# Expert weight loads: one load and its wait moved ahead of the loop that issues the others

**Profiler page.** How to read it: one execution, slowest core, us unless ns; L and a number is a source line. 1 busy time by engine, 2 the same in 40 slices (tenths; PEclk the granted TensorE clock), 3 DMA queues, 4 the chain that set the end, 5 groups by cost and what they waited for, 6 DMA issues and landing times.

```text
span 603.4 us, 7932 instructions
## 1 busy us (share of the span) xinstructions
PE 519.4 (86%) x3060; PEld 345.5 (57%) x3060; DVE 266.1 (44%) x434; ACT 159.1 (26%) x312; POOL 150.3 (25%) x129
## 2 busy tenths in 40 slices
PE   4999899999999977998942799999979897886792
PEld 3787676667667644886941455555545454442430
DVE  3200286779656655004352286534333323325067
ACT  4221445545545443114310011111111101111032
POOL 3434354546213120341001032221211111211000
PEclk9999999999999998899555899999998988888797
DMA  6432313941112115389924398999999999999613
GB/s 229 155 103 73 103 44 107 312 109 36 59 47 71 36 42 238 113 322 376 390 123 172 157 354 328 418 414 417 417 415 415 416 414 418 417 417 405 255 77 139
DMA packets 53239, 144.12 MB, mean 239 GB/s; under 512 B 11014, under 2 KB 27414, under 8 KB 45008
## 3 DMA queue, kind: packets, MB, share of 16 engines
q1 hardware_dynamic: 48160, 134.40, 58.2%
q0 software_dynamic: 5040, 9.18, 4.2%
HBM read 135.45 MB, written 16.27 MB: 251 GB/s over the span
## 4 chain that ended last, share of the span: by engine, by line
PE 39%; DMA 10%; DVE 6%; issue 5%; ACT 1%; DVEq 0%; POOLq 0%
PE bank L1401 16%; DMA gate_w<-in_w_gate 8%; PE bank L1428 7%; PE bank L1389 2%; PE bank L1197 2%; PE bank L1345 2%; PE bank L1199 2%; PE bank L1198 2%; DMA xe<-h_rows,idx_all 1%; PE bank L1414 1%; PE bank L1403 1%; PE bank L1337 1%; DVE hx L1159 1%; DVE xeT L1011 0%; DVE xeT L1015 0%
## 5 line engine op out<-in xcount | busy, mean ns | idle before, releaser
L1401 PE MATMUL bank<-gate_w,xeT 128*64 128x256 f32 x512 | 132.5, 418 | 25.5 <-issue 22.6
L1403 PE MATMUL bank<-up_w,xeT 128*64 128x256 f32 x512 | 132.8, 418 | 0.0
L479 POOL TENSOR_TENSOR w_lo<-raw,w_hi 128x1024 fp32r<-128x1024 f32 x32 | 80.6, 2521 | 130.5 <-ACT w_hi L587 130.5
L1401 PEld LDWEIGHTS bank<-gate_w,xeT 128*64 128x64 f32 x512 | 74.6, 151 | 65.2 <-issue 37.1
L1403 PEld LDWEIGHTS bank<-up_w,xeT 128*64 128x64 f32 x512 | 74.5, 151 | 0.0
L1024 DVE TENSOR_TENSOR silu_hid<-silu_hid,bank 64x256 f32<-64x256 f32 x32 | 13.5, 423 | 116.9 <-ACT silu_hid L710 116.8
L1428 PE MATMUL bank<-down_w,hidT 128*64 128x512 f32 x256 | 62.9, 612 | 1.8 <-issue 1.8
L710 ACT ACTIVATE silu_hid<-bank 64x256 f32<-64x256 f32 x32 | 12.0, 375 | 165.6 <-PE bank L1403 165.6
L1197 PE MATMUL bank<-xT_hi,w_hi 128*128 128x512 f32 x128 | 53.6, 418 | 0.8 <-ACT values L606 0.8
L587 ACT ACTIVATE w_hi<-raw 128x1024 fp32r<-128x1024 f32 x32 | 33.8, 1058 | 64.7 <-PE bank L1199 47.8
L1199 PE MATMUL bank<-xT_lo,w_hi 128*128 128x512 f32 x128 | 50.7, 396 | 0.0
(11 more groups left out here) (165 smaller groups left out, 810.0 us busy)
## 6 DMA issues: line engine op xcount, KB each, us to landing
gate_w<-in_w_gate SPq DMA_DIRECT2D x32, 1024.0 KB, 25.0
up_w<-in_w_up SPq DMA_DIRECT2D x32, 1024.0 KB, 24.2
down_w<-in_w_down SPq DMA_DIRECT2D x32, 1024.0 KB, 23.6
raw<-in_w_in SPq DMA_DIRECT2D x24, 512.0 KB, 3.9
expert_rows<-xe SPq DMA_DIRECT2D x1, 4096.0 KB, 15.0
raw<-in_w_out SPq DMA_DIRECT2D x8, 512.0 KB, 3.4
hx<-in_x SPq DMA_DIRECT2D x4, 512.0 KB, 5.2
h_rows<-hx SPq DMA_DIRECT2D x4, 512.0 KB, 10.8
```

The costliest lines, as they stand in the source:

```text
L479: nc.gpsimd.tensor_tensor(w_lo[:, slot, :], raw[:, slot, :], w_hi[:, slot, :].bitcast(F32), ALU.subtract).then_inc(s_lo, 1)
L1401: nc.tensor.matmul(GATE[h], xeT[:, m % 2, c, half(h)], gate_w[r][:, c, :], start=(c == 0), stop=(c == KD - 1))
L1403: mm = nc.tensor.matmul(UP[h], xeT[:, m % 2, c, half(h)], up_w[r][:, c, :], start=(c == 0), stop=(c == KD - 1))
```

**Timings so far.**

| | before |
|---|---|
| time, median of 3 executions | 595.97 us (588.47 to 605.16) |
| time of the profiled execution | 605.16 us |
| span of the profiled execution | 603.4 us |
| TensorE busy | 519.4 us, 86% |
| VectorE busy | 266.1 us, 44% |
| moved by DMA | 144.12 MB, mean 239 GB/s |
| loads of gate_w, up_w, down_w | 32 each, 1024 KB; issue to landing 25.0, 24.2, 23.6 us (median) |
| first product of expert 0 starts | 329.98 us |

**Task.**

```python
mix = hybrid_mixer(x, w_in, w_out, rel_bias)            # (512, 1024)
h = layer_norm(ALPHA * x + mix, ln1_g, ln1_b)
...
for g in range(N_GROUPS):                               # 4 groups of 8 experts
    cw = (combine * group_mask[..., g:g + 1]).astype(x.dtype)
    hid = silu(einsum('bsd,edf->bsef', h, w_gate[g])) * einsum('bsd,edf->bsef', h, w_up[g])
    y = y + einsum('bsef,efd->bsd', hid * cw[..., None], w_down[g])
out = layer_norm(ALPHA * h + y, ln2_g, ln2_b)
```

**Change tried.** The last load of slot 6 (down_w of expert 6) and the wait for s_scaled ahead of it are issued right behind the other two loads of expert 6, ahead of the loop over experts 7 to 31. Before, they stood in that loop, behind the loads of expert 9 (RING + 2). SyncE executes its instructions in order.

```diff
             expert_matrix(6, 6, 0)
             expert_matrix(6, 6, 1)
+            sp.wait_ge(s_scaled, T)
+            expert_matrix(6, 6, 2)
             for e in range(RING, E):
                 sp.wait_ge(s_gu, e - RING + 1)
                 expert_matrix(e % RING, e, 0)
                 expert_matrix(e % RING, e, 1)
                 sp.wait_ge(s_dn, e - RING + 1)
                 expert_matrix(e % RING, e, 2)
-                if e == RING + 2:
-                    sp.wait_ge(s_scaled, T)
-                    expert_matrix(6, 6, 2)
```

**Effect.** Change in run time: +4.2%.

| | before | changed |
|---|---|---|
| time, median of 4 executions each | 592.22 us (585.47 to 605.16) | 611.59 us (608.45 to 617.11) |
| ratio | | 1.042, 95% interval 1.031 to 1.054 |
| profiled execution: time, span | 605.16, 603.4 us | 615.01, 613.3 us |
| TensorE busy | 519.4 us, 86% | 511.7 us, 83% |
| moved by DMA | 144.12 MB | 144.12 MB |

The account below looks back on a forecast made before the run. The prediction took the full DMA engines moving weight bytes, not TensorE, to bound the expert stage. It added 22.6 us (9.4 MB / 417 GB/s) to 596.0 us for 618.6 us, predicting 618 us, range 609 to 628 us.

Parts of the forecast that it names:

- the weight bytes and not TensorE set when the last experts run: Expert stage, 375 to 550 us: DMA engines full at 417 to 418 GB/s, TensorE has gaps, so weight bytes set the last experts.
- The landing of expert 29's up weights at 542.4 us: End of expert stage: issued at 518.17 us plus median 24.2 us to landing, against expert 29's first product at 542.96 us.
- the loads waited only because SyncE issues in order: SyncE's queue: the wait moves ahead of nine loads of experts 7 to 9 that did not need it, 9.4 MB.
- the signal SyncE waits for (VectorE's last read of shift) would come no earlier and no later: Wait for s_scaled: SyncE stands from about 317 us to the same 370.4 us, VectorE using only experts already loaded.
- a debt of 9.4 MB at 417 GB/s: Expert stage: nine loads issued only after the wait, DMA without spare time later, so all landings behind come 22.6 us later.
- slack hidden in the backlog: Rival, DMA backlog: TensorE's surplus of loaded experts absorbs three loads' worth, some 8 us remain, 604 us; within 2%, chance 0.05.
- The level: Whole kernel: forecast time built on a starting time of 596.0 us plus 22.6 us, predicted as 618 us.
- The tail behind it is the same: End of kernel, behind expert 29: nothing gives the delay back, expert 29 starts 22.6 us later and what follows is unchanged.

**Why the prediction was right, and where it was off.**

The main cause of the outcome: the change makes SyncE stand 52.9 us instead of 10.5 us at a wait that only one load needs, with nine loads of 1.05 MB behind it. The DMA engines lie at 73 instead of 250 GB/s for 53 us, which leaves 9.4 MB for a stage in which they are already full at 416 GB/s to its end. Expert 29, the last but two, starts 22.4 us later after the end of routing, and the kernel takes 611.59 us, where the median before is 592.22 us over all executions and 586.97 us over those that the ratio is taken from (ratio 1.042, 1.031 to 1.054; in a second measurement 1.038, 1.034 to 1.043).

1. That the weight bytes and not TensorE set when the last experts run: right. With three, six and nine loads of 1.05 MB held back behind the wait (one, two and three experts) the start of expert 29 moved by 7.9, 14.9 and 22.4 us, about 2.4 us for each MB. A kernel bound by TensorE would have taken up at least the first three, since TensorE did not wait for weights at experts 7 and 8 in the kernels with one and with two experts held back: it first waited at expert 14 and at expert 10, in the kernel before at expert 17 and in the changed one at expert 7. The reading that this step was taken from is weaker than it looked. The landing of expert 29's up weights at 542.4 us was worked out with a median, and TensorE's start on that expert in the kernel before, at 542.96 us, follows its other work without a gap. Its last wait for weights there was 1.81 us long and stood ahead of expert 28, at 534.24 us. That the two times agree to 0.6 us is in part luck.

2. That the loads waited only because SyncE issues in order: right. With the same order of loads but no wait (a kernel that leaves out the scaling by gain and the adding of shift), expert 29 started 4.0 us earlier than before and the kernel took 589.48 us, where the kernel before took 591.15 us beside it. With the wait and its load issued by ScalarE and the whole computation kept, the 22 us were gained back, at 592.79 us.

3. That the signal SyncE waits for (VectorE's last read of shift) would come no earlier and no later: right, 52.7 us after the end of routing against 52.8 us before. VectorE's four rounds need experts 0 to 4 alone, which were loaded.

4. That a debt of 9.4 MB at 417 GB/s makes 22.6 us: right, 22.4 us at the start of expert 29. With the nine loads behind the wait cut to a sixteenth (the rest of those weights left out), the wait still 53.0 us long and the DMA engines as idle, 2.9 us remained. So neither the wait nor the idle engines cost time, only the bytes left over. The 0.6 MB that the cut loads still moved are 1.4 us of it; the rest was not looked into. The Trainium skill ("HBM Reference", section "Specifications (TRN2)") has about 425 GB/s for a core streaming alone, bounded by its 16 DMA engines, and about 358 GB/s as its share with both cores of a pair at work. The trace agrees with the first within 2%, at 416 to 418 GB/s on one core. An estimate with that page's 425 GB/s would be 22.2 us.

5. That slack hidden in the backlog might absorb three loads' worth, leaving some 8 us and 604 us: this rival did not occur. Its price was also wrong: three loads are 7.5 us of the 22.6 us, so some 15 us and 611 us would be left, inside the range of 609 to 628 us; 604 us takes six loads absorbed. TensorE's surplus of loaded experts was real before (it ran without a gap from 375 to 400 us), but it is the same bytes counted again: the surplus was used up at expert 17 in the kernel before and at expert 7 in the changed one, well ahead of expert 29.

6. The level: off. The sum started from 596.0 us, the median of three executions spread over 17 us, and came to 618; with 592.2 us, the median of four, it would have been 614.8 us. The traces show two places where executions of one and the same instruction stream differ. One is the router. Windows of 5 us each (length, then busy time of TensorE, its weight loads, VectorE, ScalarE and GpSimd, the granted clock, DMA share, GB/s), before,

```profile
290.00:295.00 5.00, 5.00 (x25) 5.00 (x26) 0.65 (x1) 0.60 (x1) 0.00 (x0) 0.50 0.98 328
295.00:300.00 5.00, 5.00 (x26) 5.00 (x26) 0.68 (x3) 0.62 (x2) 0.00 (x0) 0.50 1.03 422
300.00:305.00 5.00, 5.00 (x26) 5.00 (x25) 0.15 (x2) 1.26 (x1) 0.00 (x0) 0.50 1.01 408
```

and changed:

```profile
287.00:292.00 5.00, 4.45 (x38) 4.26 (x38) 3.20 (x8) 2.27 (x6) 0.00 (x0) 1.00 1.02 391
292.00:297.00 5.00, 5.00 (x48) 5.00 (x47) 1.39 (x3) 2.38 (x3) 0.00 (x0) 1.00 1.00 343
```

At a granted clock of 0.50 (1.2 GHz) the same products take from 289 to 306 us, at 1.00 (2.4 GHz) from 289 to 298 us: the 8 us by which routing ends later in the profiled execution of before (316.38 against 308.43 us). TensorE ran the same instructions ahead of them in both. The changed code comes after this, and the kernel without the wait shows the slow form too (routing ends at 315.94 us), so the change is not its cause; what is, stays open.

7. "The tail behind it is the same": not quite. From the start of expert 29 to the end of the span it was 60.4 us before, 55.8 and 56.0 us in the changed kernel, 59.2 us with one expert held back, 57.8 us with ScalarE's queue, and 50.2 to 50.7 us in the kernels with two experts held back, without the wait, and with the nine loads cut. Much of it lies at the branch ahead of the last two experts, where the program decides at run time whether further passes are needed. In the kernel before, TensorE's last down product ahead of the branch ended at 555.9 us and expert 30 began so:

```profile
561.16 0.66 PE L1401 MATMUL bank<-gate_w,xeT 128*64 128x256 f32 x1 [5.29 <-issue]
```

and with the nine loads cut, behind a product that ended at 545.9 us:

```profile
546.72 0.40 PE L1410 MATMUL bank<-gate_w,xeT 128*64 128x256 f32 x1 [0.80 <-issue]
```

From there to the end of the span it was 42.2 us before and 39.9 us in this one, so some 7 of the 10 us come from the gap and what follows it. Behind a gap of 4.2 to 5.3 us of an idle TensorE the products start at half clock (granted 0.50 in the 4.9 us from 561.1 us on, 0.66 us for the first product), behind the 0.8 us at full clock (1.00, 0.40 us). The traces show what the gap goes with. One packet of 16 KB in the DMA queue named "q8 instruction" moves from 558.3 to 559.4 us before, inside the gap, and TensorE resumes 1.7 us behind it:

```profile
q8 instruction: 1, 0.02, 5.7%
```

With the nine loads cut it moves from 544.0 to 545.1 us, while TensorE is still busy, and TensorE resumes again 1.6 us behind it:

```profile
q8 instruction: 1, 0.02, 5.8%
```

TensorE resumes 1.6 to 1.7 us behind the end of this packet in seven of the eight traces; in the eighth, with two experts held back, the packet ended 2.1 us ahead of expert 30 and there is no gap. What makes the packet late, and whether it is the cause, was not tried. The long tail is the likeliest reason why the kernel with six loads held back had one execution of 600.3 us, whose trace has a tail of 50.7 us, and four of 609.2 to 610.9 us: with the tail of before, 60.4 us, the first would have come to about 610 us, an estimate from those two tails. Those four left no trace, so this stays open; its ratio, 1.038, is above what 14.9 us alone would make. So is it with one expert held back: 601.17 us against 587.9 us is 13.3 us, where expert 29 started 7.9 us later. The proportion to the bytes is shown at expert 29 and not by the timed executions. On the medians of all executions the change cost 19.4 us in the first measurement and 21.7 us in the second; on those that the ratios are taken from, 24.6 and 22.9 us. The delay at expert 29 is 22.4 and 22.2 us.

**What to carry to other kernels.**

In a queue that issues in order, a wait costs the bytes that stand behind it, not its length: count what the DMA engines could have moved meanwhile and divide by the rate at which they are full later. If they are full to the end, it all comes back at the end, even where the consumer never starves near the wait. If they are never full later, it should cost nothing; no run here tried that. Put a load that hangs on a late signal behind all loads that don't, or on another engine's queue.

**What the runs showed of the hardware.**

One load of 1.05 MB issued on ScalarE's queue while SyncE's queue was full was waited for until about 13.3 us behind its issue, where a load of the same size that SyncE issued in the same instant landed 18.2 us behind its issue: the short queue was served beside the long one, at the same total of 413 GB/s.

The router's products ran at a granted clock of 0.50 (1.2 GHz) in one execution and 1.00 (2.4 GHz) in another with the same instructions ahead of them, worth 8 us.

At the branch ahead of the last two experts, TensorE's gap was 3.1 to 5.3 us in five executions and 0.8 us or less in three. In seven of the eight it ended 1.6 to 1.7 us behind a 16 KB packet of an instruction queue. The Trainium skill ("Runtime: NRT & Kernel Launch", section "Instruction fetch mechanics") says that a taken branch whose target isn't at hand waits for a DMA fetch of the target page. The traces fit that, with the packet's times above, but no run here moved the packet to show that it is the cause.
